# Eight more slots for split weights in the space of the tap matrices, and another order in the chain of the layer norms

## The chip, the cores and the metric

The kernel runs on the 8 cores of one Trainium2 chip, one program on each core with its own 128 tokens. The metric is device microseconds of the slowest core. Times are compared as medians of runs.

## The reference

A decoder trunk of two layers over 1024 positions with 1024 features, all in float32. Every sub-layer is followed by `x = LayerNorm(ALPHA * x + sublayer(x))`, so there are four such norms, and a fifth one inside the convolution module:

```python
# layer 0: mixer (spatial gating and sparse attention), then a SwiGLU FFN
x = layer_norm(ALPHA * x + hybrid_mixer(x, ...), ...)                       # projection w_out ends it
x = layer_norm(ALPHA * x + (silu(x @ w_gate) * (x @ w_up)) @ w_down, ...)   # 2816 hidden features
# layer 1: convolution module, then a SwiGLU FFN
h = x @ w_in + b_in
h = h[..., :C] * sigmoid(h[..., C:])
h = depthwise_causal_conv(h, dw_w, width=31) + dw_b
h = silu(layer_norm(h, ...))
x = layer_norm(ALPHA * x + h @ w_out + b_out, ...)
x = layer_norm(ALPHA * x + swiglu(x, ...), ...)
```

## The kernel before

**Work and its split.** Features lie on the 128 partitions, tokens along the free axis: 160 tokens per core (128 of its own and a halo of 32) up to the convolution, 128 after it. Features come in 8 tiles (KT), the hidden features of an FFN in 22 (FT). Each weight tile of 128x1024 float32 is a chunk of one stream (STREAM, lines 88 to 98; 191 chunks). SyncE loads a chunk into one of nine raw buffers (four w_raw, five late_raw once attention is over). ScalarE makes its high part (`copy` into w_hi or late_hi, line 389), VectorE its low part (raw minus high, as bf16, line 398). TensorE multiplies the high part with the activations' high and low parts in one pass (line 629) and the low part with a bf16 copy of the activations (line 636). The pair of high and low part lies in a slot: six slots (SLOTS), and a seventh (LATE_SLOTS) after attention.

**Who orders it.** `plan_stream` (lines 131 to 180) gives each chunk its raw buffer and its slot in turn, with the semaphore and the value at which the slot was last used up. A chunk's load waits until the low part of the chunk that had the same raw buffer is done, nine chunks earlier; ScalarE's copy waits until TensorE has used the slot, seven chunks earlier. How far ahead of TensorE's step s both engines split is a number per step, `linear_ahead` (lines 408 to 427), counted in chunks of the stream. It begins seven chunks ahead of the first step of a stage and rises by PACE per step. `upto(n, engine)` makes all splits up to chunk n. In the convolution the number is `conv_ahead` (six conv_out chunks by the end), and at each norm `BEHIND`.

**The stages around the change.** In `outputs(name)` of the projections w_out, down0, conv_out and down1 the eight output tiles m are added to `res` by VectorE (line 1480 or 1483, then 1485 or 1488); with tile 0 a shift is taken off (1422), and each further tile is prepared (1494). ScalarE squares each tile (1142), TensorE sums tiles and squares over the features by multiplying with a matrix of 1/1024 (`norm_share`, line 780, and `norm_squares`, lines 789, 791, 794), and VectorE first adds the squares of tiles 0 to 5 into sq_sum (1430). VectorE also makes the low parts that `linear_ahead` asks for ahead of each tile. `linear` of conv_out takes six tiles at once; then come `norm_shift`, tile 6, the shares of tiles 0 to 4 each followed by `stay_busy` (eight small bf16 products, line 505, that keep TensorE occupied), and tile 7.

The norm's chain (`norm`, lines 1144 and 1433): ScalarE copies the mean out of PSUM (1147), then squares it into rstd (1148); VectorE centers tile 0 (1440), takes the variance (1456), centers tiles 1 to 3; ScalarE takes the root (1150), VectorE the reciprocal (1460), and then for each tile VectorE scales (1445), ScalarE writes the high part of the result and the result (1161, 1162), VectorE the low part (1451), GpSimd the bf16 copy (1595).

Norms are numbered e: 0 after w_out, 1 after down0, 2 in the convolution module, 3 after conv_out, 4 after down1. In the convolution part of the 31 taps of each of the 8 channel tiles is done by TensorE with diagonal matrices (`taps(c)`, line 827; matrices of tiles 1, 2, 5, 6 in one region, those of 0, 3, 4 and later 7 in another), the rest by VectorE (1511 to 1527). Ahead of the squares of tile 6 in norm 2 ScalarE loads the table of the root (1125).

In an FFN the hidden tile f takes gate and up (two steps): ScalarE copies (1209), VectorE adds (1565), ScalarE silu (1215), VectorE multiplies (1573), and every second f ScalarE and VectorE make the parts (1220, 1221, 1560). The order written out for f = 21 on VectorE is: sum, product, the splits asked for, then the low part of tiles 20 and 21. The first two tiles of a down projection are taken together.

## Time and profile before

| what | us |
|---|---|
| median of 3 runs | 586.47 (584.74 to 599.45) |
| the profiled execution, its own time | 585.28 |
| its span, slowest core (first to last instruction) | 582.5 |
| spans of the eight cores | 579.7 to 582.5 |
| mean granted TensorE clock of the slowest core | 0.960 |

Rows of a timeline read: start in us from the span's start, duration in us (of all instructions of the row from the first start to the last end), engine, line, operation, output and inputs, how many, and in brackets how long the engine sat idle before it and what ended that. Rows of the windows read: stretch, its length, busy time and instructions of each engine, the granted TensorE clock as a share of full speed, busy share of the DMA engines, GB/s. Rows of the chain: start, duration, engine, what it writes, line.

### The profile page before, as it was taken

Reading aid. Unit: us, or ns where it says so; the run is one execution under the profiler, and the core shown is the slowest. Engines: PE = TensorE matmul, PEld = TensorE weight load, DVE = VectorE, ACT = ScalarE, POOL = GpSimd, SP = SyncE. Lnnn points to the kernel's source line nnn. Section 1 sums busy time; section 2 is a strip of 40 time slices with the busy share of each in tenths; the row PEclk is TensorE's granted clock in tenths of the full one; section 3 lists DMA queues with packets and bytes.
Section 4 is the critical chain, followed back from the end, with each engine's and each line's share of the span. In section 5 each row is a group of like instructions: output and inputs, shape, how many; then the busy total and the mean of one; then the engine's idle time right before and its main releaser. Section 6 shows DMA issues by size and latency. Waiting matters only on the chain.

```text
span 582.5 us, 11679 instructions; the slowest of 8 cores (579.7 to 582.5 us)
## 1 busy us (share of the span) xinstructions
PE 523.5 (90%) x4436; PEld 459.9 (79%) x4436; DVE 446.2 (77%) x902; ACT 370.6 (64%) x699; POOL 59.8 (10%) x120
## 2 busy tenths in 40 slices
PE   5999999969888997999998997899798699997994
PEld 3657897746566686999998997898788699997993
DVE  2654403586887588899996997799986889999695
ACT  3453414578667656798885857624437589898773
POOL 5100000231000170200005001002001010000000
PEclk8799999999998998999999998999899799999898
DMA  8880466788121086599998794352441639999961
GB/s 236 227 280 1 146 128 132 163 143 232 38 55 55 1 250 221 160 299 339 330 301 249 230 321 160 109 167 88 145 145 38 181 113 311 338 343 308 324 183 36
DMA packets 39843, 109.61 MB, mean 188 GB/s; under 512 B 3667, under 2 KB 14803, under 8 KB 39619
## 3 DMA queue, kind: packets, MB, share of 16 engines
q1 hardware_dynamic: 39040, 106.41, 60.1%
q0 software_dynamic: 640, 2.09, 1.4%
q8 instruction: 35, 0.57, 0.4%
q10 hardware_dynamic: 108, 0.38, 0.2%
q14 instruction: 20, 0.16, 0.1%
HBM read 108.26 MB, written 0.60 MB: 187 GB/s over the span
## 4 chain that ended last, share of the span: by engine, by line
PE 55%; DVE 25%; issue 9%; ACT 7%; DMA 3%; SPq 0%; POOL 0%; DVEq 0%; ACTq 0%
PE ps L629 19%; PE ps L636 9%; DVE w_lo L398 8%; PE ps L537 5%; PE ps L563 4%; PE ps L827 3%; PE ps L742 3%; ACT w_hi L389 3%; PE ps L545 2%; PE ps L728 2%; PE ps L569 2%; DMA w_raw<-in_x_t 2%; DMA w_raw<-in_weights 1%; DVE late_lo L398 1%; PE ps L587 1%
## 5 line engine op out<-in xcount | busy, mean ns | idle before, releaser
L398 DVE TENSOR_TENSOR w_lo<-w_raw,w_hi 128x1024 bf16<-128x1024 f32 x81 | 98.5, 1233 | 18.8 <-ACT w_hi L389 18.4
L389 ACT CAST w_hi<-w_raw 128x1024 fp32r<-128x1024 f32 (+1 forms) x85 | 86.4, 1035 | 13.4 <-DMA w_raw<-in_weights 8.6
L398 DVE TENSOR_TENSOR w_lo<-late_raw,w_hi 128x1024 bf16<-128x1024 f32 x75 | 90.9, 1222 | 4.8 <-ACT w_hi L389 4.6
L629 PE MATMUL ps<-act_r,w_hi 128*128 128x320 f32 (+1 forms) x480 | 86.7, 321 | 3.1 <-DVE q_f L1291 2.0
L389 ACT CAST w_hi<-late_raw 128x1024 fp32r<-128x1024 f32 x75 | 77.3, 1041 | 4.4 <-PE ps L636 4.4
L629 PEld LDWEIGHTS ps<-act_r,w_hi 128*128 128x128 f32 (+1 forms) x480 | 72.2, 190 | 4.2 <-DVE q_f L1291 2.4
L629 PE MATMUL ps<-act_r_m,w_hi 128*128 128x256 f32 x352 | 53.8, 294 | 2.0 <-DVE act_r_m L1451 2.0
L629 PE MATMUL ps<-h_r,w_hi 128*128 128x320 f32 (+1 forms) x304 | 48.1, 310 | 5.1 <-ACT w_hi L389 4.4
L629 PEld LDWEIGHTS ps<-h_r,w_hi 128*128 128x128 f32 x304 | 43.8, 199 | 6.4 <-ACT w_hi L389 5.4
L629 PEld LDWEIGHTS ps<-act_r_m,w_hi 128*128 128x128 f32 x352 | 46.6, 193 | 2.5 <-issue 2.3
L636 PE MATMUL ps<-act_b,w_lo 128*128 128x160 bf16 (+1 forms) x480 | 42.4, 234 | 2.7 <-DVE w_lo L398 2.7
L1664 POOL TENSOR_SCALAR_AFFINE_SELECT diag<-cols 128x512 f32<-128x512 f32 (+1 forms) x36 | 27.1, 791 | 163.8 <-PE ps L636 70.7
L636 PEld LDWEIGHTS ps<-act_b,w_lo 128*128 128x128 bf16 (+1 forms) x480 | 32.0, 98 | 8.4 <-DVE w_lo L398 3.2
L827 PE MATMUL ps<-conv_x,diag 128*128 128x128 f32 x274 | 34.9, 290 | 4.2 <-issue 4.2
L537 PE MATMUL ps<-x_r,w_hi 128*128 128x512 f32 (+1 forms) x128 | 33.7, 418 | 5.3 <-DVE x_r L395 3.1
L827 PEld LDWEIGHTS ps<-conv_x,diag 128*128 128x128 f32 x274 | 33.9, 205 | 4.6 <-issue 4.5
L537 PEld LDWEIGHTS ps<-x_r,w_hi 128*128 128x128 f32 x128 | 25.0, 205 | 15.1 <-DVE x_r L395 6.9
L742 PE MATMUL ps<-probs_t,v_sel_win 128*64 128x128 f32 x256 | 24.1, 295 | 5.8 <-ACT probs_t L1082 3.1
L505 PE MATMUL ps<-ident_b 128*128 128x128 bf16 x272 | 23.0, 247 | 5.6 <-DVE rstd L1456 2.7
L1142 ACT ACTIVATE square<-res 128x160 f32<-128x160 f32 (+1 forms) x32 | 10.3, 323 | 27.3 <-DVE res L1488 20.5
L636 PE MATMUL ps<-act_b_m,w_lo 128*128 128x128 bf16 x352 | 26.4, 221 | 0.0
L505 PEld LDWEIGHTS ps<-ident_b 128*128 128x128 bf16 x272 | 20.2, 113 | 7.7 <-DVE rstd L1456 3.7
(244 smaller groups left out, 1021.0 us busy)
## 6 DMA issues: line engine op xcount, KB each, us to landing
w_raw<-in_weights SPq DMA_DIRECT2D x94, 512.0 KB, 6.3
late_raw<-in_weights SPq DMA_DIRECT2D x88, 512.0 KB, 6.6
w_raw<-in_x_t SPq DMA_DIRECT2D x8, 512.0 KB, 5.9
nbias<-bias_scratch SPq DMA_DIRECT2D x6, 512.0 KB, 13.1
w<-in_w SPq DMA_DIRECT2D x1, 1024.0 KB, 10.1
nbias_late<-bias_scratch SPq DMA_DIRECT2D x2, 512.0 KB, 18.4
nbias<-bias_scratch SPq DMA_DIRECT2D x8, 112.0 KB, 9.3
res<-in_x_own POOLq DMA_DIRECT2D x1, 640.0 KB, 8.6
```

What stands on the lines that cost most here:

```text
L389: nc.scalar.copy(out, raw).then_inc(hi_done, 1)
L398: e.tensor_tensor(lo_part(c, 0, c.cols), raw, hi_part(c, 0, c.cols), ALU.subtract).then_inc(c.lo[0], 1)
L505: nc.tensor.matmul(ps[:, b, 0:P], ident_b[:], ident_b[:], start=True, stop=True)
L537: nc.tensor.matmul(ps[:, banks[h], 0:n], hi_part(c, k * P, (k + 1) * P), x_r[:, x, k, t0 + h * n:t0 + (h + 1) * n], start=(k == 0 and x == ...
L545: last = nc.tensor.matmul(ps[:, banks[h], 0:n], lo_part(c, k * P, (k + 1) * P), x_b[:, k, t0 + h * n:t0 + (h + 1) * n], start=False, stop= ...
L563: nc.tensor.matmul(out, x_r[:, x, k, t * P:(t + 1) * P], hi_part(c, *cut), start=(k == 0 and x == 0), stop=False)
L569: last = nc.tensor.matmul(out, x_b[:, k, t * P:(t + 1) * P], lo_part(c, *cut), start=False, stop=(k == KT - 1))
L629: nc.tensor.matmul(ps[0:m, b, 0:2 * t], hi_part(c, o_, o_ + m), x(k)[0], start=(k == 0), stop=False)
L636: last = nc.tensor.matmul(ps[0:m, b, 0:t], lo_part(c, o_, o_ + m), x(k)[1], start=False, stop=(k == tiles - 1))
L742: last = nc.tensor.matmul(ps[at % 2 * DH:(at % 2 + 1) * DH, b, 0:P], v, probs_t[0:w, gi % 3, j * P:(j + 1) * P], start=(at < 2), stop=(at ...
L827: last = nc.tensor.matmul(taps_sum(c), diag[c][:, j, :], conv_x[:, c, CONV_W - 1 - j:CONV_W - 1 - j + TM], start=(j == 0), stop=(j == PE_T ...
L1664: last = nc.gpsimd.affine_select(out=diag[c][:, at:at + n, :], in_=cols[:, t0:t0 + n].unsqueeze(2).broadcast_to([P, n, P]), compare_op=ALU ...
```

## The change

Three parts.

Slots: eight more slots are laid over the diagonal matrices, five over those of tiles 1, 2, 5 and 6 (free after the taps of tile 6, value KT-1 of taps_full) and three over those of tiles 0, 3, 4 and 7 (free after the taps of tile 7). From chunk conv_out 7 on, fifteen slots are used in turn. The number of raw buffers stays nine.

Split plan: ScalarE splits up to ten chunks of the conv_out and gate1 stages after the square of tile 5 in norm 2 and up to twelve after that of tile 6. For conv_out `linear_ahead` is 12 chunks for tiles 0 to 5, 13 and 15 for tiles 6 and 7 (before: 7, 7, 7, 8, 9, 10, 11, 12). Worked through the planner's recurrence, the steps of gate1 and up1 are one chunk further ahead than before, up1 21 the same, down1 0 to 5 two or three further. On VectorE `held` limits the splits ahead of the last output tiles, and the rest come after tile 7, ahead of the norm: one split in w_out (before: ahead of tile 6), one in down0 (before: three ahead of tile 7, now two), one in conv_out (the 13th chunk), none in down1.

Norm's chain: ScalarE squares the mean ahead of copying it; VectorE takes the variance ahead of centering tile 0, then centers tiles 0 to 2. VectorE adds the squares of tiles 0 to 4 alone; TensorE takes the squares of tiles 5 and 6 as products of their own.

```diff
+TAP_SLOTS = (5, 3)
...
+    last_slot += [(sems["taps_full"], KT - 1)] * TAP_SLOTS[0] + [(sems["taps_full"], KT)] * TAP_SLOTS[1]
+    deep = WEIGHTS.index(("conv_out", 0)) + SLOTS + LATE_SLOTS
...
+    turn = (deep - early) % len(late_slots)
+    deep_slots = list(range(SLOTS + LATE_SLOTS, SLOTS + LATE_SLOTS + sum(TAP_SLOTS))) + late_slots[turn:] + late_slots[:turn]
...
+            if weights >= deep:
+                c.slot = deep_slots[(weights - deep) % len(deep_slots)]
...
+        if name == "conv_out":
+            paced = after(("conv_out", 0), (11, 12, 14)[max(i - (KT - 3), 0)])
         linear_ahead.append(int(paced))
...
-            pe.wait_ge(ln_sqsum, (KT - 3) * (e + 1))
+            pe.wait_ge(ln_sqsum, (KT - 4) * (e + 1))
             nc.tensor.matmul(ps[:, 7, 0:t], mean_w[:], sq_sum[:, 0:t], start=True, stop=False)
-            pe.wait_ge(ln_sq, KT * e + KT - 1)
-            nc.tensor.matmul(ps[:, 7, 0:t], mean_w[:], square[:, KT - 2, 0:t], start=False, stop=False)
+            for k in (KT - 3, KT - 2):
+                pe.wait_ge(ln_sq, KT * e + k + 1)
+                nc.tensor.matmul(ps[:, 7, 0:t], mean_w[:], square[:, k, 0:t], start=False, stop=False)
             norm_share(e, KT - 1)
...
             act.wait_ge(ln_sums, 2 * e + 1)
+            nc.scalar.activation(rstd[:, 0:t], ps[:, 6, 0:t], ACT.Square).then_inc(ln_mean, 1)
             nc.scalar.copy(mean[:, 0:t], ps[:, 6, 0:t]).then_inc(ln_mean, 1)
-            nc.scalar.activation(rstd[:, 0:t], ps[:, 6, 0:t], ACT.Square).then_inc(ln_mean, 1)
...
                 norm_square(2, KT - 3)
+                upto(after(("conv_out", 0), SLOTS + LATE_SLOTS + 2), act)
                 norm_square(2, KT - 2)
+                upto(after(("conv_out", 0), SLOTS + LATE_SLOTS + 4), act)
                 norm_square(2, KT - 1)
...
-            centered(0)
-
-            dve.wait_ge(ln_mean, 2 * e + 2)
             dve.wait_ge(ln_sums, 2 * e + 2)
             nc.vector.tensor_tensor(rstd[:, 0:t], ps[:, 7, 0:t], rstd[:, 0:t], ALU.subtract).then_inc(ln_var, 1)
-            for k in range(1, 4):
+            dve.wait_ge(ln_mean, 2 * e + 2)
+            for k in range(3):
                 centered(k)
...
+            held = linear_ahead[STEP[name, KT - 3]] if name.endswith("_out") else linear_ahead[STEP[name, KT - 1]] - (name == "down0")
             for m in range(KT):
-                upto(linear_ahead[STEP[name, m]], dve)
+                upto(min(linear_ahead[STEP[name, m]], held), dve)
...
-                if m >= 3:
+                if 3 <= m < KT - 1:
                     square_sum(e, m - 2)
+            upto(min(linear_ahead[STEP[name, KT - 1]], held + 1), dve)
             norm(e)
```

## Rows read from the trace of the kernel before

**Rows 1.** The page's part 1: busy time, share of the span, instructions.
```profile
PE 523.5 (90%) x4436; PEld 459.9 (79%) x4436; DVE 446.2 (77%) x902; ACT 370.6 (64%) x699; POOL 59.8 (10%) x120
```

**Rows 2.** The chain in order of time, between conv_out and gate1.
```profile
463.14 1.98 ACT w_hi L389 x2
...
471.79 2.46 DVE w_lo L398 x3
```

**Rows 3.** Timeline of the last norm (e = 4), after output tile 7.
```profile
572.46 0.29 DVE L1488 TENSOR_TENSOR res<-res,ps 128x128 f32<-128x128 f32 x1
572.66 0.28 DVE L1430 TENSOR_TENSOR sq_sum<-sq_sum,square 128x128 f32<-128x128 f32 x1
...
573.10 0.46 PE L789 MATMUL ps<-sq_sum,mean_w 128*128 128x128 f32 x2 [0.50 <-DVE sq_sum L1430]
...
573.62 0.39 PE L780 MATMUL ps<-res,mean_w 128*128 128x128 f32 x2
...
574.04 0.27 ACT L1147 COPY mean<-ps 128x128 f32<-128x128 f32 x1 [0.95 <-PE ps L780]
...
574.54 0.28 DVE L1456 TENSOR_TENSOR rstd<-ps,rstd 128x128 f32<-128x128 f32 x1
```

**Rows 4.** Timeline of w_out: split ahead of tile 6, tile 7, variance (e = 0).
```profile
221.14 1.22 DVE L398 TENSOR_TENSOR w_lo<-late_raw,w_hi 128x1024 bf16<-128x1024 f32 x1
...
223.69 0.32 DVE L1488 TENSOR_TENSOR res<-res,ps 128x160 f32<-128x160 f32 x1
...
226.04 0.32 DVE L1456 TENSOR_TENSOR rstd<-ps,rstd 128x160 f32<-128x160 f32 x1
```

**Rows 5.** Timeline of down0: tile 7 and variance (e = 1).
```profile
351.33 0.32 DVE L1488 TENSOR_TENSOR res<-res,ps 128x160 f32<-128x160 f32 x1
...
353.69 0.32 DVE L1456 TENSOR_TENSOR rstd<-ps,rstd 128x160 f32<-128x160 f32 x1
```

**Rows 6.** Timeline of norm 2, from TensorE's small products to the first output tile.
```profile
430.79 1.95 PE L505 MATMUL ps<-ident_b 128*128 128x128 bf16 x32
...
432.42 0.31 ACT L1142 ACTIVATE square<-conv_y 128x128 f32<-128x128 f32 x1 [4.64 <-DVE conv_y L1527]
...
434.18 0.28 DVE L1456 TENSOR_TENSOR rstd<-ps,rstd 128x128 f32<-128x128 f32 x1
...
434.92 1.28 ACT L1161 ACT_TABLE_LOAD   x1
...
436.30 0.49 ACT L1161 ACTIVATE act_r_m<-conv_y,cols 128x128 fp32r<-128x128 f32 x1
```

**Rows 7.** Timeline of conv_out and the norm after it (e = 3).
```profile
443.54 1.23 DVE L398 TENSOR_TENSOR w_lo<-w_raw,w_hi 128x1024 bf16<-128x1024 f32 x1 [0.47 <-ACT w_hi L389]
...
445.28 1.50 PE L636 MATMUL ps<-act_b_m,w_lo 128*128 128x128 bf16 x24
...
455.29 2.06 PE L629 MATMUL ps<-act_r_m,w_hi 128*128 128x256 f32 x8
...
457.81 0.35 DVE L1485 SCALAR_TENSOR_TENSOR res<-ps,cols,res 128x128 f32<-128x128 f32 x1
...
458.48 1.22 DVE L398 TENSOR_TENSOR w_lo<-late_raw,w_hi 128x1024 bf16<-128x1024 f32 x1
...
459.94 0.35 DVE L1485 SCALAR_TENSOR_TENSOR res<-ps,cols,res 128x128 f32<-128x128 f32 x1
...
462.51 0.28 DVE L1456 TENSOR_TENSOR rstd<-ps,rstd 128x128 f32<-128x128 f32 x1
```

**Rows 8.** Windows of 1 us: the one in which the clock falls.
```profile
454.00:455.00 1.00, 1.00 (x7) 0.94 (x8) 1.00 (x3) 1.00 (x2) 0.00 (x0) 0.56 0.77 119
```

**Rows 9.** Timeline of the start of down1.
```profile
540.95 2.36 DVE L398 TENSOR_TENSOR w_lo<-late_raw,w_hi 128x1024 bf16<-128x1024 f32 x2 [1.72 <-ACT w_hi L389]
...
543.23 0.41 DVE L1560 TENSOR_TENSOR h_r<-h_f,h_r 128x256 fp32r<-128x256 f32 x1
...
544.62 2.63 PE L636 MATMUL ps<-h_b,w_lo 128*128 128x128 bf16 x44
```

More of the change, by code:

```diff
@@ L286, in build @@
     rstd = over("rstd", [P, TX])
+    upper_hi, o, n = sb("upper_hi", [P, TAP_SLOTS[0], CHUNK], F32R, region[0])
+    upper_lo, o, n = sb("upper_lo", [P, TAP_SLOTS[0], CHUNK], BF16, o + n)
+    upper_end = o + n
     diag = {c: over(f"diag_{c}", [P, PE_TAPS[c], P]) for c in (1, 2, 5, 6)}
-    assert region[0] <= nc.sbuf_usable_end
+    assert upper_end <= region[0] <= nc.sbuf_usable_end
+    lower_hi, o, n = sb("lower_hi", [P, TAP_SLOTS[1], CHUNK], F32R, vgm_o)
+    lower_lo, o, n = sb("lower_lo", [P, TAP_SLOTS[1], CHUNK], BF16, o + n)
+    assert o + n <= x_o
     region[0] = vgm_o
@@ L332, in build @@
     chunks = plan_stream({"raw_in": raw_in, "hi_done": hi_done, "lo_dve": lo_dve, "lo_pool": lo_pool,
-                          "kv_full": kv_full, "vt_full": vt_full, "gv_full": gv_full, "lin_full": lin_full})
+                          "taps_full": taps_full, "kv_full": kv_full, "vt_full": vt_full, "gv_full": gv_full, "lin_full": lin_full})
     ordered = [chunks[item] for item in STREAM]
@@ L366, in hi_part @@
     def hi_part(c, n0, n1):
+        at = c.slot - SLOTS - LATE_SLOTS
+        if at >= 0:
+            return upper_hi[:, at, n0:n1] if at < TAP_SLOTS[0] else lower_hi[:, at - TAP_SLOTS[0], n0:n1]
         return w_hi[:, c.slot, n0:n1] if c.slot < SLOTS else late_hi[:, c.slot - SLOTS, n0:n1]
     def lo_part(c, n0, n1):
+        at = c.slot - SLOTS - LATE_SLOTS
+        if at >= 0:
+            return upper_lo[:, at, n0:n1] if at < TAP_SLOTS[0] else lower_lo[:, at - TAP_SLOTS[0], n0:n1]
         return w_lo[:, c.slot, n0:n1] if c.slot < SLOTS else late_lo[:, c.slot - SLOTS, n0:n1]
@@ L1428, in square_sum @@
             if k > 1:
-                dve.wait_ge(ln_sqsum, (KT - 3) * e + k - 1)
+                dve.wait_ge(ln_sqsum, (KT - 4) * e + k - 1)
             nc.vector.tensor_tensor(sq_sum[:, 0:t], square[:, 0, 0:t] if k == 1 else sq_sum[:, 0:t], square[:, k, 0:t],
@@ L1464, in norm @@
                     scaled(k)
-                if k + 4 < KT:
-                    centered(k + 4)
+                if k + 3 < KT:
+                    centered(k + 3)
                 if k >= 2 and e < 4:
@@ L1548, in vector_program @@
                     upto(conv_ahead(c, 4), dve)
-                    if c >= 3:
+                    if 3 <= c < KT - 1:
                         square_sum(2, c - 2)
```

## The prediction

> **What bounds the kernel now.** I read the busy times first: TensorE is busy for 523.5 of 582.5 us, VectorE for 446.2, and no engine is full [rows 1]. A mean says little, so I took the chain of waits in order of time next. It runs through TensorE in the FFN of layer 0 and through both down projections. It leaves TensorE between stages: at conv_out, at the norms, and where gate1 begins. There it stands on ScalarE's and VectorE's splits, such as 1.98 us of two copies in norm 3 and 2.46 us of three low parts behind it [rows 2]. The change works in those places only, so I took the timeline around each norm, then windows for the clock.
>
> Two things are to be seen. Behind the last output tile each norm spends about 2 us before the variance: 572.46 to 574.54 in norm 4 [rows 3], 223.69 to 226.04 in norm 0 [rows 4], 351.33 to 353.69 in norm 1 [rows 5]. And in conv_out VectorE takes 2.13 us per tile from tile 3 on, a split in each (457.81 to 459.94), while TensorE waits [rows 7].
>
> **The change part by part.** All sums are made against the profiled execution's 585.28 us (span 582.5 and 2.8 around it); the median of the runs shown, 586.47, is 1.2 above.
>
> *Norm 4, after down1.* Before: tile 7 ends at 572.75, then VectorE adds a square (1430), TensorE starts on sq_sum at 573.10, and takes the sum of tile 7 at 573.62, so a pair of products every 0.26; the mean leaves at 574.04, the variance begins at 574.54 [rows 3]. Now sq_sum and the squares of tiles 5 and 6 are ready earlier, and TensorE does them (three pairs, 0.8 us) beside tile 7. Behind 572.75 come a hand-over of 0.1, the pair of tile 7 (0.4 to its end) and ScalarE's square (0.3): the variance begins at 573.7. The added pair costs nothing here, as TensorE had nothing but waiting; without that cover it costs 0.26. Three centerings instead of four stand before the reciprocal, beside ScalarE's root. **-0.85.**
>
> *Norm 0, after w_out.* The split at 221.14 leaves the way of tile 6, 1.14 us on VectorE; TensorE was far ahead and doesn't bind. Tile 7 ends at 222.87 instead of 224.01. The split then fills VectorE until 224.0, while TensorE and ScalarE need till about 223.9 for sums and square. Variance at 224.05 instead of 226.04 [rows 4]. **-2.0.** What is late next is the split itself: a longer one would hold the variance. Its load is asked for 1.7 us later, into DMA queues that still have work.
>
> *Norm 1, after down0.* Tile 7 waits for TensorE either way and ends at 351.65. The split behind it ends at 352.75; variance there instead of 353.69 [rows 5]. **-0.95**; if the moved split weren't hidden at all it would give 1.1 back.
>
> *Norm 2.* TensorE runs 32 small products until 432.74 [rows 6] and begins the sums only then, one pair more than before (+0.26), against 0.3 saved in the order of ScalarE and VectorE. **-0.1.** ScalarE has new work ahead of the square at 432.42: four copies of 1.0 us behind the square of tile 5 (three wait for the taps of tile 6, done at 424.9), until 427.9; the root's table and its dummy, 1.5; the square of tile 6; two copies until 431.7. That leaves 0.7 of room in the 4.64 idle before [rows 6]. For these copies the chunks must have landed; by the order of low parts the last of their raw buffers comes free about 422, and a load takes some 6 us, so about 428 for a copy due at 431.
>
> The table load lasts 1.28 us and the next activation starts 0.10 after it, 436.30 [rows 6]. The Trainium skill, "ScalarE: Activation LUTs", section "What ACT_TABLE_LOAD costs", puts every switch of the set at 2.66 us, load and drain. By that page the two copies would end after 432.42 and the square of tile 7 come about 0.5 late, an estimate from its figure: norm 2 at +0.4 instead of -0.1. By that row it doesn't, and I go by the row.
>
> *conv_out and norm 3: where both signs lie.* VectorE now makes six low parts in a row ahead of tile 0: from 443.07 (the 0.47 of waiting for ScalarE goes) at 1.14 each (two take 2.36) [rows 7, 9] until 449.9. Tile 0's sum is done at 450.5, before it was done while TensorE still worked on the other five. TensorE ends its six tiles at 446.78 as before [rows 7] and so is idle for 3.8 us. The shift's round (TensorE, ScalarE, VectorE) puts tile 1 at 451.9. From there a tile takes 2.13-1.14 = 1.0, no split between: tile 7 begins at 457.85, ends at 458.5, against 460.29. That is VectorE's own price, -1.8.
> TensorE has to follow. At full clock: tile 6, 8 and 8 products, 1.1 and 0.5 (a third of 1.50); a share and its eight small products 0.7 (0.23, and a quarter of 1.95), five of them; tile 7, 1.6. From 451.1 on, and with the share of tile 4 not before 455.5: ready at 457.8, just in time. At half clock (8 products take 2.06 [rows 7], the clock at 0.56 when they start [rows 8]) it is 3.1 + 7.1 + 3.1 from 451.1, so 464.4. In the profile the clock fell in the pauses of this very stage [rows 8], with less idling than 3.8 us in one piece. So I expect it to fall and to come back before tile 7: ready at 460.0, tile 7 ends at 460.7. Bounds 458.5 and 465.1.
> Behind tile 7 the squares of tiles 5 and 6 are late candidates too: ScalarE copies chunks 13 to 15 there (3 us). I take 1.25 to the variance: 461.95 against 462.51, **-0.55**. ScalarE's two copies behind the root vanish from norm 3 [rows 2]: they ended 0.4 after VectorE's first scaled tile. **-0.4**. Of the three splits behind norm 3 one was made before it, and that one returns after gate1's first sum: **0** for VectorE, which sets gate1's pace. Together -0.95; ends -3.1 (full clock) and +4.8 (half clock to the end).
>
> *The slots themselves.* They are needed for the early copies, since seven slots don't hold twelve chunks. They don't deepen the loads: nine raw buffers stay, and a load still waits for the low part nine chunks before. In gate1 one chunk more is ahead, at unchanged pace. At the start of down1 this counts: VectorE makes one split instead of two (1.14) ahead of the parts of hidden tiles 20 and 21, which began at 543.23 behind the two of 540.95 [rows 9], and TensorE's first tile finds its chunks 1 to 4 us earlier. Its products with low parts began at 544.62 and can begin at 543.0. The new pauses (until 540.9 for the last copy, then for the parts) may halve the clock in them, which takes up to 2.2 back (44 products in 2.63 [rows 9]). Ends -1.6 and +0.6, I take **-0.6**.
>
> Sum: -0.85-2.0-0.95-0.1-0.95-0.6 = -5.45. 585.28-5.45 = **579.8 us**.
>
> **The rivals.**
> *The clock holds:* TensorE stays at full speed through conv_out and down1: -0.85-2.0-0.95-0.1-3.1-1.6 = -8.6, 576.7. For it: VectorE's part of the sum needs nothing else. Against: 3.8 us of idling.
> *The norms give half:* the variance was bound by another path than the one shortened (the square of tile 7, TensorE's order, the moved splits not hidden). Then norms 0, 1 and 4 give 1.9 instead of 3.8, and the rest stays: 581.7; with conv_out at its middle to +0.5, 583. For it: four engines' hand-overs of 0.1 each which I only estimate.
> *The slots do nothing:* the copies come at no better time, since VectorE's low parts and nine raw buffers set everything; conv_out, norm 3 and down1 unchanged: -3.9, 581.4. For it: the number of loads in flight is the same.
> *Slower:* VectorE's block ahead of tile 0 starves TensorE, the clock stays at half through tile 7, and the shares with their small products, not VectorE, set the stage: +4.8 there, +0.6 in down1, against -3.9 from norms 0, 1, 2 and 4. That is +1.5, 586.8. It decides if half clock lasts from 449 past 460. For it: the product bound above. Against: in the profile the clock was back at full some us after work resumed.
>
> **How the numbers follow.** Forecast 0.48, clock holds 0.14, norms give half 0.20, slots do nothing 0.10, slower 0.08. The run-to-run spread of undisturbed runs (584.74 to 586.47) adds about 1 us on each side. The range 575.7 to 586.5 leaves out parts of the first and the last rival. A change of 2%, 11.7 us, is about what a measurement of this kernel tells from no change; faster than 573.6 needs more than the best rival gives: 0.04. Slower than 597 needs a stall that no row shows: 0.02. Within: 0.94.
>
> **What would show it.** Right: from the end of tile 7 to the variance 1.0 to 1.2 us in norms 0, 1 and 4; no split between tiles 6 and 7 of w_out; six low parts in a row from about 443 (less 3 us inherited from norms 0 and 1), then tiles 1.0 apart; a stretch at clock 0.5 in conv_out that ends before tile 7; no copy of ScalarE in norm 3; gate1 at the same 3.0 us per hidden tile; one low part ahead of the last parts at down1. Wrong: a variance that still starts 2 us after tile 7 (norms); TensorE ready for tile 7 before 458 or after 462 of the old time (clock); the square of tile 7 in norm 2 held by copies; DMA waits on ScalarE that were absent before; w_out's variance held by the moved split.

## The result, and the profile after

The changed kernel runs in 583.1 us (median of 14 runs, 579.93 to 619.23) against 586.48 for the kernel before (14 runs): ratio 0.9941, 95% interval 0.9923 to 0.9959. That is 3.4 us less. Three of the 14 runs of the kernel before and two of those of the changed kernel were slow ones, more than 12 us above the median, and the ratio leaves them out. The forecast was 579.8, so 5.45 less than the 585.28 of the profile; the profiled execution of after took 582.27, which is 3.0 less. Of the seven terms norm 0 came as forecast, and norms 1, 2 and 4 within 0.25; conv_out gave 0.9 more than forecast, and gate1 and the start of down1 each took 0.9 more.

The cores of the changed kernel, from the page of the cores:

```profile
core 2: 576.5 us, clock 0.976
core 3: 578.5 us, clock 0.967
...
core 5: 580.5 us, clock 0.969
core 6: 575.3 us, clock 0.973
```

I cut every core's trace at the same instructions and took the median of each stretch over the eight cores. Most parts have the same length on seven or eight cores within a few hundredths of a us, far better than the time of a run. Where the clock fell on some of the cores they do not, and there the median hides the spread: conv_out's tiles 0 to 7 take 9.4 to 9.7 on six cores of the changed kernel, 11.0 on core 3 and 8.6 on core 5, and in the kernel before norm 3 and down1's stretch from the last parts to tile 0 differ by up to 0.7 and 1.1 between cores. Before and after are the kernels; a stretch runs from or to the last addition of a tile's sum.

| stretch | before | after | change | forecast |
|---|---|---|---|---|
| w_out: tile 0 to end of tile 7 | 19.02 | 17.88 | -1.14 | |
| norm 0: end of tile 7 to variance | 2.15 | 1.26 | -0.89 | -2.0 with the row above |
| norm 1: the same | 2.04 | 1.34 | -0.70 | -0.95 |
| norm 2: last channel tile to variance | 1.80 | 1.53 | -0.27 | -0.1 |
| conv_out: first product to sum of tile 0 | 7.08 | 12.19 | +5.11 | |
| conv_out: tile 0 to end of tile 7 | 15.29 | 9.65 | -5.64 | |
| norm 3: end of tile 7 to variance | 2.01 | 1.05 | -0.96 | |
| norm 3: variance to first product of gate1 | 4.13 | 3.74 | -0.39 | -0.95 for these four |
| gate1: first product to first sum | 8.47 | 7.64 | -0.83 | |
| gate1 and up1: sums of hidden tiles 0 to 21 | 63.03 | 64.72 | +1.69 | 0 for these two |
| down1: sum of tile 21 to the last parts | 5.09 | 3.95 | -1.14 | |
| down1: last parts to tile 0 | 2.93 | 4.85 | +1.92 | |
| down1: tile 0 to end of tile 7 | 26.36 | 25.89 | -0.47 | -0.6 for these three |
| norm 4: end of tile 7 to variance | 1.80 | 1.10 | -0.70 | -0.85 |

The changes add up to -4.4, and the median core ends 4.8 earlier (581.85 to 577.08). The slowest core, which is the metric, ends only 2.0 earlier in the profile (582.5 to 580.5): core 5 lost 1.5 at the start of gate0 and 1.6 in norm 2 to a halved clock (below). It also came to the first tile of w_out 2.0 later than in the profile of before, ahead of everything that the change touches: the cores get there between 203.0 and 207.1 us in this profile, between 204.6 and 206.3 in that of before.

The *norm after down1* (norm 4), the end of the kernel, on core 5 (timeline; columns as in the rows of before):

```profile
571.01 0.39 PE L801 MATMUL ps<-res,mean_w 128*128 128x128 f32 x2
571.23 0.39 PE L810 MATMUL ps<-sq_sum,mean_w 128*128 128x128 f32 x2
571.25 0.29 DVE L1511 TENSOR_TENSOR res<-res,ps 128x128 f32<-128x128 f32 x1
571.46 0.61 PE L813 MATMUL ps<-square,mean_w 128*128 128x128 f32 x4
...
571.90 0.39 PE L801 MATMUL ps<-res,mean_w 128*128 128x128 f32 x2
572.13 0.39 PE L816 MATMUL ps<-square,mean_w 128*128 128x128 f32 x2
572.33 0.28 ACT L1169 ACTIVATE rstd<-ps 128x128 f32<-128x128 f32 x1 [0.44 <-PE ps L801]
...
572.64 0.29 DVE L1477 TENSOR_TENSOR rstd<-ps,rstd 128x128 f32<-128x128 f32 x1 [1.10 <-ACT rstd L1169]
```

Against [rows 3]: TensorE no longer waits for VectorE's square sum. But tile 7 ends at 571.54, and its share starts at 571.90 only, since TensorE came out of tile 7's own products at 571.01 and works without a pause through the share of tile 6, sq_sum and the two squares, 0.22 each. I had put these three pairs wholly beside tile 7; one of them is not.

*Norm 0* on the same core, against [rows 4]: the split is behind tile 7 now, ends at 225.75, and the variance follows at 225.88 (forecast: both at once).

```profile
224.29 0.32 DVE L1511 TENSOR_TENSOR res<-res,ps 128x160 f32<-128x160 f32 x1
...
224.53 1.22 DVE L417 TENSOR_TENSOR w_lo<-late_raw,w_hi 128x1024 bf16<-128x1024 f32 x1
...
225.88 0.33 DVE L1477 TENSOR_TENSOR rstd<-ps,rstd 128x160 f32<-128x160 f32 x1
```

*conv_out*, core 2, against [rows 7]. Six low parts stand in a row (the last five to 446.0), TensorE idles for 3.72, and then tiles come 0.98 apart (448.71, 449.69) without a split between:

```profile
439.12 1.21 DVE L417 TENSOR_TENSOR w_lo<-w_raw,w_hi 128x1024 bf16<-128x1024 f32 x1
...
441.39 4.62 DVE L417 TENSOR_TENSOR upper_lo<-late_raw,upper_hi 128x1024 bf16<-128x1024 f32 x4
...
446.65 0.80 PE L793 MATMUL ps<-res,mean_w 128*128 128x128 f32 x2 [3.72 <-DVE res L1508]
...
447.80 0.29 DVE L1446 TENSOR_TENSOR res<-res,shift 128x128 f32<-128x128 f32 x1 [1.20 <-ACT shift L1154]
...
448.71 0.35 DVE L1508 SCALAR_TENSOR_TENSOR res<-ps,cols,res 128x128 f32<-128x128 f32 x1
...
449.69 0.35 DVE L1508 SCALAR_TENSOR_TENSOR res<-ps,cols,res 128x128 f32<-128x128 f32 x1
...
455.00 0.29 DVE L1506 TENSOR_TENSOR res<-res,ps 128x128 f32<-128x128 f32 x1 [0.64 <-PE ps L657]
```

The windows of 1 us of the same core show the clock: half from about 446.2 to 449.6, back at full long before tile 7, which then waited 0.64 for TensorE. The other cores idle for the same 3.72 us, and their clocks differ: six of the eight cores are at half for 3.4 us as here, core 3 for 6.9, where tile 7 waits 2.19 for TensorE, and core 5 not at all, where it waits 0.12.

```profile
446.00:447.00 1.00, 0.35 (x1) 0.35 (x2) 0.56 (x3) 0.00 (x0) 0.00 (x0) 0.60 1.03 352
447.00:448.00 1.00, 1.00 (x6) 1.00 (x6) 0.20 (x1) 0.28 (x1) 0.00 (x0) 0.50 1.09 279
...
449.00:450.00 1.00, 1.00 (x11) 0.99 (x11) 0.86 (x5) 0.31 (x1) 0.00 (x0) 0.70 0.82 229
450.00:451.00 1.00, 1.00 (x17) 0.98 (x15) 0.86 (x5) 0.31 (x1) 0.00 (x0) 1.00 1.06 320
```

*gate1 and down1*, core 2. In the first hidden tile the added split waits 0.45 for a copy that ScalarE makes behind its copy of the sums, and ScalarE's silu stands behind that copy too. In down1, against [rows 9], one low part stands ahead of the parts as forecast (535.63), but three stand between the parts and the sum of tile 0 (541.31), with 0.70 of waiting for ScalarE, whose copies come behind the root's table:

```profile
467.90 1.05 ACT L408 CAST w_hi<-w_raw 128x1024 fp32r<-128x1024 f32 x1
...
468.97 1.28 ACT L1239 ACT_TABLE_LOAD   x1
468.98 1.23 DVE L417 TENSOR_TENSOR w_lo<-w_raw,w_hi 128x1024 bf16<-128x1024 f32 x1 [0.45 <-ACT w_hi L408]
...
535.63 1.23 DVE L417 TENSOR_TENSOR lower_lo<-late_raw,lower_hi 128x1024 bf16<-128x1024 f32 x1 [1.72 <-ACT lower_hi L408]
...
536.77 0.42 DVE L1584 TENSOR_TENSOR h_r<-h_f,h_r 128x256 fp32r<-128x256 f32 x1
537.11 1.22 DVE L417 TENSOR_TENSOR lower_lo<-w_raw,lower_hi 128x1024 bf16<-128x1024 f32 x1
...
537.84 4.01 PE L657 MATMUL ps<-h_b,upper_lo 128*128 128x128 bf16 x40
...
539.03 1.23 DVE L417 TENSOR_TENSOR lower_lo<-w_raw,lower_hi 128x1024 bf16<-128x1024 f32 x1 [0.70 <-ACT lower_hi L408]
540.17 1.22 DVE L417 TENSOR_TENSOR w_lo<-w_raw,w_hi 128x1024 bf16<-128x1024 f32 x1
541.31 0.28 DVE L1503 SCALAR_TENSOR_TENSOR res<-res,ps 128x128 f32<-128x128 f32 x1
```

### The profile page after: what moved, and what is told of

It is laid out like the page before. It is cut to its first block, busy times and chain, and to the rows that moved or that the text cites. A ratio compares the mean times of both kernels' runs of the same rounds, so it can differ in the third digit from the quotient of the medians.

```text
span 580.5 us, 11689 instructions; the slowest of 8 cores (575.3 to 580.5 us)
## 1 busy us (share of the span) xinstructions
PE 520.9 (90%) x4446; PEld 457.7 (79%) x4446; DVE 445.5 (77%) x897; ACT 370.5 (64%) x699; POOL 59.8 (10%) x120
## 4 chain that ended last, share of the span: by engine, by line
PE 54%; DVE 25%; issue 9%; ACT 8%; DMA 3%; SPq 0%; POOL 0%; ACTq 0%; DVEq 0%
PE ps L650 18%; PE ps L657 9%; DVE w_lo L417 5%; PE ps L558 5%; PE ps L584 4%; PE ps L849 3%; PE ps L763 3%; DVE upper_lo L417 3%; PE ps L566 2%; PE ps L749 2%; ACT w_hi L408 2%; PE ps L590 2%; DMA w_raw<-in_x_t 2%; DMA w_raw<-in_weights 1%; PE ps L608 1%
## 5 line engine op out<-in xcount | busy, mean ns | idle before, releaser
L417 DVE TENSOR_TENSOR w_lo<-w_raw,w_hi 128x1024 bf16<-128x1024 f32 x66 | 80.6, 1236 | 20.1 <-ACT w_hi L408 19.9
L408 ACT CAST w_hi<-w_raw 128x1024 fp32r<-128x1024 f32 (+1 forms) x70 | 71.1, 1034 | 11.2 <-DMA w_raw<-in_weights 6.3
L417 DVE TENSOR_TENSOR w_lo<-late_raw,w_hi 128x1024 bf16<-128x1024 f32 x57 | 68.9, 1222 | 3.1 <-ACT w_hi L408 2.9
L408 ACT CAST w_hi<-late_raw 128x1024 fp32r<-128x1024 f32 x57 | 58.6, 1042 | 4.4 <-PE ps L657 4.4
L1688 POOL TENSOR_SCALAR_AFFINE_SELECT diag<-cols 128x512 f32<-128x512 f32 (+1 forms) x36 | 27.1, 791 | 162.9 <-PE ps L657 72.3
L558 PEld LDWEIGHTS ps<-x_r,w_hi 128*128 128x128 f32 x128 | 26.2, 213 | 13.3 <-DVE x_r L414 4.7
L650 PE MATMUL ps<-h_r,w_hi 128*128 128x320 f32 (+1 forms) x200 | 31.4, 306 | 1.7 <-ACT w_hi L408 1.0
L650 PE MATMUL ps<-act_r_m,w_hi 128*128 128x256 f32 x192 | 28.9, 291 | 1.8 <-DVE sum_f L1589 0.9
L650 PEld LDWEIGHTS ps<-h_r,w_hi 128*128 128x128 f32 x200 | 28.6, 188 | 2.2 <-ACT w_hi L408 1.3
L650 PEld LDWEIGHTS ps<-act_r_m,w_hi 128*128 128x128 f32 x192 | 24.9, 190 | 2.4 <-DVE sum_f L1589 1.1
L526 PEld LDWEIGHTS ps<-ident_b 128*128 128x128 bf16 x272 | 17.9, 104 | 11.0 <-DVE rstd L1477 3.0
L749 PE MATMUL ps<-ident,probs 128*128 128x128 f32 (+1 forms) x138 | 24.2, 293 | 2.1 <-DVE probs L1366 2.0
```

What stands on the lines that cost most here:

```text
L408: nc.scalar.copy(out, raw).then_inc(hi_done, 1)
L417: e.tensor_tensor(lo_part(c, 0, c.cols), raw, hi_part(c, 0, c.cols), ALU.subtract).then_inc(c.lo[0], 1)
L526: nc.tensor.matmul(ps[:, b, 0:P], ident_b[:], ident_b[:], start=True, stop=True)
L558: nc.tensor.matmul(ps[:, banks[h], 0:n], hi_part(c, k * P, (k + 1) * P), x_r[:, x, k, t0 + h * n:t0 + (h + 1) * n], start=(k == 0 and x == ...
L650: nc.tensor.matmul(ps[0:m, b, 0:2 * t], hi_part(c, o_, o_ + m), x(k)[0], start=(k == 0), stop=False)
L749: last = nc.tensor.transpose(ps[0:w, b, j * P:(j + 1) * P], probs[:, u % 2, c0:c0 + w], ident[:])
```

## The experiments

### The two parts alone

`norms_only` is the kernel before with the norm chain, the square sums and `held`, but with seven slots and the old plan. All edits here are shown against the changed kernel, and this one and the next in their main lines only:

```diff
-TAP_SLOTS = (5, 3)
...
-            if weights >= deep:
-                c.slot = deep_slots[(weights - deep) % len(deep_slots)]
...
-            paced = after(("conv_out", 0), (11, 12, 14)[max(i - (KT - 3), 0)])
```

> The kernel before with the norm chain of the change (order of square and copy, three centerings, the square of tile 5 summed by TensorE, the splits held behind tile 7), but seven slots and the old split plan in conv_out. Theory 'the norms carry it': tile 7 to variance goes from 2.0 to 1.3 us in norms 1 and 4, w_out ends 1.1 and its variance 1.9 us earlier, norm 3 about 0.7 earlier; together 3.5 to 4 us below the kernel before on each core, ratio 0.993 to 0.995, about as fast as the changed kernel. Rival 'the slots carry it': at most 1 us below the kernel before, ratio above 0.998.

Measured: 581.93 us, ratio 0.9912 (0.9881 to 0.9943). Norms 1 and 4 go to 1.34 and 1.09, w_out to 17.89, all as in the changed kernel. Here `held` moves one split of conv_out behind tile 7 and one behind norm 3: tile 0 to 7 takes 13.85 and not 15.29, and gate1's first sum comes 1.1 later.

`slots_only` is the changed kernel with the norm chain, square sums and the splits of w_out and down0 of before:

```diff
-            held = linear_ahead[STEP[name, KT - 3]] if name.endswith("_out") else linear_ahead[STEP[name, KT - 1]] - (name == "down0")
+            held = linear_ahead[STEP[name, KT - 3]] if name == "conv_out" else len(ordered)
...
```

> The changed kernel with the norm chain, the sum of squares and the splits of w_out and down0 as they were before; the fifteen slots and the split plan of conv_out stay. Theory 'the norms carry it': norms 0, 1 and 4 as before (2.0 us from tile 7 to variance), conv_out and norm 3 about 1.4 us shorter, the first hidden tile of gate1 1.7 longer, down1's first tile 1.9 later behind parts that come 1.1 earlier: 0 to 1 us below the kernel before, ratio 0.998 to 1.000. Rival 'the slots carry it': 2.5 us or more below it, ratio 0.996 or less.

Measured: 587.16 us, ratio 1.0002 (0.9984 to 1.0020). conv_out and norm 3 gain 0.64 (+5.11, -5.14, -0.22, -0.39), not the 1.4 expected, gate1 gives back 0.86, down1 0.31. The norms carry the whole gain; the slots as planned are worth nothing that these runs can tell from nothing. The interval of `norms_only` overlaps that of the changed kernel, so neither of the two is shown to be the faster.

### The two edits within the norm

`sums_back` puts the square of tile 5 back to VectorE, `order_back` puts the copy of the mean and the centering of tile 0 back in front:

```diff
 sums_back
-            pe.wait_ge(ln_sqsum, (KT - 4) * (e + 1))
+            pe.wait_ge(ln_sqsum, (KT - 3) * (e + 1))
...
-            for k in (KT - 3, KT - 2):
-                pe.wait_ge(ln_sq, KT * e + k + 1)
-                nc.tensor.matmul(ps[:, 7, 0:t], mean_w[:], square[:, k, 0:t], start=False, stop=False)
+            pe.wait_ge(ln_sq, KT * e + KT - 1)
+            nc.tensor.matmul(ps[:, 7, 0:t], mean_w[:], square[:, KT - 2, 0:t], start=False, stop=False)
 order_back
+            nc.scalar.copy(mean[:, 0:t], ps[:, 6, 0:t]).then_inc(ln_mean, 1)
             nc.scalar.activation(rstd[:, 0:t], ps[:, 6, 0:t], ACT.Square).then_inc(ln_mean, 1)
-            nc.scalar.copy(mean[:, 0:t], ps[:, 6, 0:t]).then_inc(ln_mean, 1)
...
```

> The changed kernel, but VectorE again adds the squares of tiles 0 to 5 and TensorE takes only that of tile 6 by itself. If this sum stood on the way to the variance, tile 7 to variance goes from 1.1 (norm 4) and 1.3 (norms 0 and 1) back by 0.3 to 0.6 us. If the order of ScalarE's square and copy gave it all, the distance stays within 0.1.

> The changed kernel, but ScalarE copies the mean ahead of squaring it and VectorE centers tile 0 ahead of the variance, as before. If the order stood on the way, tile 7 to variance goes back by 0.3 us (one copy of 0.27) in norms 0, 1 and 4, and the two parts add up to the 0.7 to 0.9 that the change gave. If it was free, the distance stays within 0.1.

Measured, tile 7 to variance in norms 0, 1, 3 and 4: with the changed kernel 1.26, 1.34, 1.05, 1.10; `sums_back` 1.81, 1.81, 1.60, 1.60 (+0.47 to +0.55); `order_back` 1.49, 1.56, 1.25, 1.29 (+0.19 to +0.23). In norms 1 and 4 the two add up to 0.69, the 0.70 that the change gave. In `sums_back` the idle time that went is back, norm 4 on core 2, with the 0.49 in brackets:

```profile
572.11 0.28 DVE L1453 TENSOR_TENSOR sq_sum<-sq_sum,square 128x128 f32<-128x128 f32 x1
...
572.54 0.46 PE L810 MATMUL ps<-sq_sum,mean_w 128*128 128x128 f32 x2 [0.49 <-DVE sq_sum L1453]
...
573.79 0.29 DVE L1476 TENSOR_TENSOR rstd<-ps,rstd 128x128 f32<-128x128 f32 x1 [1.40 <-ACT rstd L1168]
```

### Is it the clock?

`busy_gaps` fills TensorE's pauses with small products whose result nobody reads:

```diff
+                if items[0] == ("down1", 0) and k in (FT - 4, FT - 2):
+                    stay_busy(7, 24 if k == FT - 4 else 12)
...
                 linear(*((name, m) for m in range(first)))
+                if name == "conv_out":
+                    stay_busy(7, 7 * BUSY)
...
                     pe.wait_ge(*step)
-                    stay_busy(7, BUSY)
+                    stay_busy(7, BUSY + BUSY // 2)
```

> The changed kernel with small bf16 products in TensorE's pauses: 24 and 12 at the start of down1 (ahead of hidden tiles 18 and 20, where it idles 1.81 and 0.98 us), 56 after conv_out's first six tiles (idle for 3.7), and 12 instead of 8 at each of the four waits in norms 0 to 3. Nothing that is waited for comes earlier. Theory 'the pauses cost by the clock they bring': in down1 the 44 products with low parts take 2.6 us and not 4.5, so parts to tile 0 goes from 4.85 to about 3.0; in conv_out tile 6's products are ready earlier but tiles 1.0 apart stay VectorE's, so at most 0.6 less there; the 1.5 us slips at the start of gate0 and of the convolution are absent on all eight cores; slowest core 2 to 3.5 below the changed kernel. Rival 'the pauses themselves are the cost and low clock hides in VectorE's pace': parts to tile 0 stays within 0.5 of 4.85 and the time within 0.5.

Measured: 581.74 us, ratio 0.9917 (0.9888 to 0.9945). At gate0 and at the convolution no core slips. In the profiles of the ten kernels without the added products (before and changed among them) 34 of 160 starts of these two stages (eight cores, two stages each) took 1.5 us longer at half clock; in the four with them, 0 of 64. conv_out and norm 3 gain 0.56. One expectation missed, and it is the useful one: at the start of down1 the clock is at 1.00 from the first added product on (on cores 2, 3 and 6 after 3.4 us at half ahead of it), 40 low-part products take 2.41 and not 4.01, and parts to tile 0 takes its 4.85 all the same, with TensorE waiting 1.01 for the sum. Core 2:

```profile
536.83 2.41 PE L659 MATMUL ps<-h_b,upper_lo 128*128 128x128 bf16 x40
...
538.68 1.22 DVE L417 TENSOR_TENSOR w_lo<-w_raw,w_hi 128x1024 bf16<-128x1024 f32 x1
...
539.82 0.28 DVE L1507 SCALAR_TENSOR_TENSOR res<-res,ps 128x128 f32<-128x128 f32 x1
540.13 0.29 DVE L1515 TENSOR_TENSOR res<-res,ps 128x128 f32<-128x128 f32 x1
540.47 0.49 PE L795 MATMUL ps<-res,mean_w 128*128 128x128 f32 x2 [1.01 <-DVE res L1515]
```

So my theory that the halved clock costs the 1.92 us falls: VectorE's splits take just as long. The profile of the changed kernel says the same by itself, once its cores are compared. On cores 0, 1, 5 and 6 the 40 products ran at full clock in 2.41, on the others they took 4.01 to 4.49, and from the last parts to tile 0 it is 4.85 on all eight. Core 0 of the changed kernel:

```profile
535.64 0.41 DVE L1584 TENSOR_TENSOR h_r<-h_f,h_r 128x256 fp32r<-128x256 f32 x1
...
536.71 2.41 PE L657 MATMUL ps<-h_b,upper_lo 128*128 128x128 bf16 x40
...
540.49 0.29 DVE L1511 TENSOR_TENSOR res<-res,ps 128x128 f32<-128x128 f32 x1
```

A halved clock that lasts is not free, though: on cores 3 and 7, where the products took 4.49, tiles 0 to 7 of down1 take 27.1 and 27.0, not 25.9. The time as a whole is 1.4 below the changed kernel by the medians (ratios 0.9917 and 0.9941, with overlapping intervals), 0.5 on the median core of the profiles and 1.9 on the slowest (578.6 and 580.5), all under the 2 to 3.5 expected.

### down1's start

`down1_order` takes away what TensorE's two pauses wait for:

```diff
-                upto(linear_ahead[STEP[f"gate{layer}", f]], act)
+                upto(linear_ahead[STEP[f"gate{layer}", f]] + (layer == 1 and f == FT - 1), act)
...
+                if f == FT - 1 and layer:
+                    parts(f - 1)
                 upto(linear_ahead[STEP[f"up{layer}", f]], dve)
```

> The changed kernel, but at hidden tile 21 of layer 1 VectorE makes the low part of tiles 20 and 21 ahead of the split, and ScalarE copies one chunk (the one that down1's hidden tile 18 waits for) in its 1.52 us pause ahead of the silu. Theory 'the two pauses of down1 are this copy and these parts': the first goes (-1.8), the second shrinks to about 0.5, so from the sum of tile 21 to tile 0 of down1 it takes 1.5 to 2.4 us less by the pauses, and up to 1.9 more less if the clock then stays at full. Rival 'the load sets it' (the copied chunk lands only then): within 0.5 of the changed kernel.

Measured: both pauses shrink (the copy's to nothing, the parts' to 0.66), the parts come 2.4 earlier, and tile 0 only 0.9, as all four splits now stand behind the parts. TensorE then idles 2.96 in one piece (core 2, until 543.62), the clock halves afterwards, and tile 7 ends 0.65 later than in the changed kernel. On core 4 the clock held, tiles 0 to 7 take 25.9 and not 27.4 to 27.5 as on the others, and the 0.9 is kept. A wait was only moved, to a worse place.

`down1_tile0` lets VectorE take the sum of tile 0 ahead of the low parts of chunks 7 and 8:

```diff
-                upto(min(linear_ahead[STEP[name, m]], held), dve)
+                ahead = min(linear_ahead[STEP[name, m]], held)
+                upto(min(ahead, after(("down1", 6))) if name == "down1" and m == 0 else ahead, dve)
...
                 ins.then_inc(sum_done, 1)
+                if name == "down1" and m == 0:
+                    upto(ahead, dve)
```

> The changed kernel, but at down1 VectorE makes only the low part of chunk 6 ahead of the sum of tile 0, and those of chunks 7 and 8 right behind it. busy_gaps showed that at full clock (44 products in 2.4 us, done at 539.4 on core 2) tile 0 still waited for VectorE. Theory 'two bounds of one length, TensorE at half clock and VectorE's two added splits': with VectorE's alone taken away the shares' first product still waits for the 44 products at half clock, so tile 0's sum is up to 1.5 us earlier but tile 7 ends within 0.3. Rival 'VectorE's splits alone set it': tile 7 ends 1.0 us or more earlier.

Measured: both for tile 0, on different cores of one run. On cores 0 to 3 the clock held through the same two pauses (1.82 and 0.97), parts to tile 0 takes 2.8, and tile 7 ends 1.7 earlier. On cores 4 to 7 it fell, and parts to tile 0 takes 4.4 on three of them and 3.5 on core 7, where it came back sooner. What the edit does to tile 7 there can't be read: from about 551 on the clock of these four cores stood at 0.81, and tiles 0 to 7 took 29.6 to 30.0 and not 26.2 (last section). The 40 products with low parts on core 0 and on core 4, with what VectorE then does:

```profile
537.11 2.41 PE L657 MATMUL ps<-h_b,upper_lo 128*128 128x128 bf16 x40
...
538.55 0.29 DVE L1504 SCALAR_TENSOR_TENSOR res<-res,ps 128x128 f32<-128x128 f32 x1 [0.94 <-PE ps L657]
...
539.16 4.49 PE L657 MATMUL ps<-h_b,upper_lo 128*128 128x128 bf16 x40
...
541.77 0.29 DVE L1504 SCALAR_TENSOR_TENSOR res<-res,ps 128x128 f32<-128x128 f32 x1 [2.54 <-PE ps L657]
```

With that, all four cases are measured for the stretch from the last parts to tile 0. With the splits ahead of the sum it takes 4.85, at half clock and at full clock. With two of them behind it, it takes 3.5 to 4.4 at half clock and 2.8 at full. VectorE's splits are the longer bound and TensorE at half clock the next one close behind: mending the clock alone gives nothing, the splits alone 0.4 to 1.3, both 2.0.

### conv_out and gate1

`tile0_early` makes four of the six low parts ahead of tile 0 and two behind its sum:

```diff
-            paced = after(("conv_out", 0), (11, 12, 14)[max(i - (KT - 3), 0)])
+            paced = after(("conv_out", 0), (11, 12, 14)[max(i - (KT - 3), 0)] if i else 9)
...
                 ins.then_inc(sum_done, 1)
+                if name == "conv_out" and m == 0:
+                    upto(linear_ahead[STEP[name, 1]], dve)
```

> The changed kernel, but in conv_out VectorE takes the sum of tile 0 after four of its six low parts and makes the other two while TensorE and ScalarE make the shift. Theory 'the row of splits costs only by the round of the shift behind it': from conv_out's first product to tile 1 about 1.2 us less (the 1.20 idle ahead of the shift's subtraction goes), TensorE's pause shrinks from 3.7 to 1.4 us and tile 7 ends 1.0 to 1.4 earlier. Rival 'TensorE sets the pace behind the pause (half clock)': tile 7 ends within 0.3 of the changed kernel's.

Measured: tile 0 comes 2.27 earlier, tile 0 to 7 takes 0.25 more, so tile 7 ends 2.0 earlier; norm 3's variance is 0.48 further behind it; net -1.5 on the median core. Tile 7's gain is more than expected, half a us of it goes back in the norm.

`gate1_copy` makes the copy that gate1's first split waits for at the end of norm 3:

```diff
-                upto(after(BEHIND[e], AT_ONCE - 1 + LATE_SLOTS), act)
+                upto(after(BEHIND[e], AT_ONCE - 1 + LATE_SLOTS + (e == 3)), act)
```

> The changed kernel, but ScalarE makes the copy of the chunk that the plan added for gate1's first step at the end of norm 3, in its 2.5 us of idling, not behind the copy of the first sums. Theory 'VectorE stood on this copy': the first hidden tile of gate1 takes 4.1 us instead of 4.6 and all 22 are 0.45 shorter. Rival 'the added split itself is the cost': no change, as the row of splits sets VectorE's pace.

Measured: the 22 hidden tiles take 63.79 and not 64.72, -0.93 on all eight cores. The wait of 0.45 was half of it; the other half is the silu, which no longer stands behind the copy on ScalarE. The one run as a whole took 584.07. Five of its eight cores slipped at gate0, and cores 0 and 1 ran the end of the kernel at 0.81 (last section).

### Together, and the loads

`no_slots` is `norms_only` with 12 instead of 8 small products at each wait of norms 0 to 3. `best` joins `busy_gaps` (24 products in conv_out), `tile0_early`, `down1_tile0` and `gate1_copy`. `best_half` is `best` with half of each load left out in layer 1's FFN:

```diff
+        if c.item[0] in ("gate1", "up1", "down1"):
+            src, dst = src[:, 0:CHUNK // 2], dst[:, 0:CHUNK // 2]
```

> All that gained, together: the changed kernel with the small products of busy_gaps (24 and not 56 in conv_out, whose pause is shorter now), tile 0 of conv_out after four low parts, tile 0 of down1 ahead of the low parts of chunks 7 and 8, and gate1's added copy at the end of norm 3. By the segments: conv_out and norm 3 -1.5, gate1 -0.9, down1's start -1.5, no clock slip at gate0 and the convolution (up to -1.5 on the slowest core): 4 to 5 us below the changed kernel, 578 to 579 us, ratio to the kernel before 0.985 to 0.988. Rival 'the loads are the next bound' (the DMA engines are full from 475 to 550 us, and gate1_copy and tile0_early have waits of ScalarE for loads that the changed kernel has not): the segments from gate1 to tile 7 of down1 give back 1.5 us or more, 580.5 or above.

> The kernel 'best' with only the first half of each weight chunk of layer 1's FFN loaded (the second half of the loads of gate1, up1 and down1 is left out; splits and products stay as they are). Theory 'loads are the next bound': ScalarE's waits for loads vanish and gate1 to tile 7 of down1 gets 1 us or more shorter than in 'best'. Rival 'engines set it': the same segments within 0.3.

> The kernel with the norm chain alone (seven slots, old plan), with 12 instead of 8 small products at each of the four waits in norms 0 to 3. If the slots are worth nothing even with the clock held, it runs as fast as busy_gaps, ratio about 0.991; the 1.5 us slips at gate0 and the convolution are absent on all cores, which the norm chain alone had on five cores of eight at gate0.

Measured: `best` 575.39 us, ratio 0.9804 (0.9774 to 0.9834); `best_half` 576.10, ratio 0.9812 (0.9780 to 0.9845); `no_slots` 579.22, ratio 0.9870 (0.9836 to 0.9904). In `best` every stretch from gate0 on is the same on all cores, but for 0.9 in gate1 on one and up to 0.4 in norm 2: parts to tile 0 in down1 2.81, tile 0 to 7 26.20, and the median core ends at 572.49, 4.6 below that of the changed kernel. It is faster than the 578 to 579 that I expected. The ratios of these three kernels rest on two comparable runs of the kernel before. From gate1 to tile 7 of down1 the loads are no bound: with DMA traffic at 170 GB/s, not 325 (last number of the windows from 480 to 490 below, first `best`, then `best_half`), the stretches from gate1 to tile 7 keep their length within 0.02, although ScalarE's waits for loads, 0.2 and 0.4 on core 2 of `best`, vanish.

```profile
480.00:490.00 10.00, 10.00 (x110) 9.45 (x109) 10.00 (x16) 8.86 (x18) 0.00 (x0) 1.00 0.99 325
```

```profile
480.00:490.00 10.00, 10.00 (x108) 9.58 (x109) 10.00 (x16) 9.43 (x19) 0.00 (x0) 1.00 0.57 170
```

`best` and `no_slots` ran on one chip: 575.39 against 579.22. The 3.8 us are not all the slots' and the mending's. In `no_slots` nothing keeps TensorE busy at the end of gate1 and the start of down1: on seven of its cores the clock was at half there until 1.4 to 1.7 us behind the start of the last parts, and parts to tile 0 takes 3.8 to 4.0, not the 2.8 of core 2, where it was back ahead of them. About 1 us of the 3.8 is this clock. How much of the rest the mending would give with seven slots was not tried. `no_slots` is also 2.5 faster than `busy_gaps`, where the same time was expected. The two ran on different chips, and the stretches do not bear the difference out: from w_out's first tile to the end the median core of `no_slots` takes 0.7 more.

## Why the prediction was right, and where it was not

**Right.** The norms give the gain, by the mechanism named, and the sum lies in the range. That the stretches add up to within 1.1 of the forecast (-4.4 against -5.45) is in part luck: conv_out gave 0.93 more than its term, and gate1 and down1 took 0.86 and 0.91 more than theirs. Norm 0: -2.03 against -2.0. Norm 3's -0.4 from ScalarE's vanished copies: -0.39. The rival that the norms give half is out: norms 0, 1 and 4 give 3.4 of the 3.8, and `sums_back` and `order_back` show both edits at work in norms 0, 1, 3 and 4. The clock did fall in conv_out and did come back before tile 7 on seven of eight cores. Of the signs named, the distance from tile 7 to the variance came out at 1.26, 1.34 and 1.10 in norms 0, 1 and 4, so in two of three above the 1.0 to 1.2 given.

**Norms 1 and 4: a term mis-sized.** -0.70 in each against -0.95 and -0.85. The step that failed is "The added pair costs nothing here, as TensorE had nothing but waiting". After the last output's products TensorE comes free 0.5 us before tile 7 ends, and four pairs of 0.22 don't fit in that: the share of tile 7 starts 0.36 after it and not 0.1.

**conv_out and norm 3: mis-sized, -1.88 against -0.95.** I had tile 7 end 0.4 later than before; it ended 0.5 earlier. The half clock lasted 3.4 us on most cores and not till near tile 7, so VectorE's pace of one tile in 0.98 ruled with a wait of 0.64 at tile 7. And tile 7 to variance was 1.05, not 1.25. Both ends given for this term were too wide. With the clock held (`busy_gaps`) conv_out and norm 3 give 2.4, not 3.1, in part since the variance then comes 1.53 behind tile 7. And the +4.8 for half clock to the end counts tile 7 alone: 465.1 with the 1.25 to the variance and the 0.4 of the copies makes 3.4 more than before, so the rival "slower" adds up to about 585.4 and not 586.8.

**gate1: the step "that one returns after gate1's first sum: 0 for VectorE" failed.** The first sum came 0.83 earlier, but the 22 tiles took 1.69 more, all of it in the first one, +0.86 in all. A returned split needs its copy, and ScalarE made that between the sums' copy and the silu, so VectorE waited for both. `gate1_copy` gets 0.93 of it back.

**down1: +0.31 against -0.6.** The step that failed is the one from "Its products with low parts began at 544.62 and can begin at 543.0" to an earlier tile 0. The products did begin earlier (core 2: 4.6 us behind the end of the sum of tile 21, before 6.8), but tile 0 waited for VectorE, 4.85 behind the last parts and not 2.93. I counted the low parts ahead of the parts of tiles 20 and 21 (right, -1.14) and looked for a cost in TensorE's clock. I did not count those behind the parts. My own count of the plan said "down1 0 to 5 two or three further", and each such chunk is 1.14 us of VectorE ahead of tile 0. `busy_gaps` and four cores of the changed kernel show that the clock alone is not the cost, `down1_tile0` that the splits are, with the clock as the next bound.

**The slowest core.** The sum of the stretches is -4.4, the metric -3.4 (and -2.0 in the profiled spans). Half-clock slips of 1.5 us fall on a few cores, differently in each execution, and the metric takes the worst of eight. No term of my sum held them, and the profile of before shows three at the convolution's start. The added products remove them. The cores also enter w_out up to 4.1 us apart in the profile of the changed kernel and 1.8 in that of before, which no run here explains.

**Norm 2 and the table load.** In norm 2 the table load takes 1.28 and its dummy starts 0.01 behind it; the square of tile 7 found ScalarE idle for 1.92, core 2:

```profile
423.33 1.28 ACT L1147 ACT_TABLE_LOAD   x1
424.62 0.20 ACT L1147 ACTIVATE table<-eps 128x1 f32<-128x1 f32 x1
...
424.93 1.98 ACT L408 CAST upper_hi<-late_raw 128x1024 fp32r<-128x1024 f32 x2
428.82 0.31 ACT L1164 ACTIVATE square<-conv_y 128x128 f32<-128x128 f32 x1 [1.92 <-DVE conv_y L1551]
```

The 2.66 us of the Trainium skill ("ScalarE: Activation LUTs", section "What ACT_TABLE_LOAD costs") do not show in this kernel, before or after: each of the 13 loads per core takes 1.28, the next instruction starts within 0.1 of its end, and most often the one ahead has ended 0.02 before it. Going by the row was right. My own room of 0.7 was too small as well: no copy waited for a load, and the last two ended at 426.9.

## What to carry to other kernels

Work that a deeper buffer lets an engine do earlier still stands somewhere in that engine's queue: count what the plan puts on both sides of each hand-over, behind the last critical instruction too, for every engine that takes part in it (a split is a copy on ScalarE as well). Where two bounds of nearly the same length lie side by side, removing one shows little or nothing, so test them together before calling either free; and compare the cores of one profile first, as they may already hold the case that an experiment would make. In a metric that is the slowest of eight cores, a slip of 1.5 us at one stage start in five eats into a gain that all cores have; a few small products in each pause removed the slips, at no cost that the time of the run shows.

## What the runs showed of the hardware

The granted clock does not answer alike to like idling. At the start of down1 in the changed kernel seven cores have the same two pauses of 1.8 and 1.0 us, with the same work ahead. Cores 0, 1 and 6 stayed at 1.00, cores 2 and 4 were at 0.50 for 3.4 us behind them, cores 3 and 7 for 6.8. In the one run of `down1_tile0` the same pauses left cores 0 to 3 at 1.00 and brought cores 4 to 7 to 0.50. At gate0's start in the changed kernel, core 3 fell to half for 3 us and core 2 did not, with the same products and pauses before; this is core 3:

```profile
226.00:227.00 1.00, 0.39 (x2) 0.42 (x3) 1.00 (x4) 1.00 (x4) 0.49 (x2) 0.89 0.00 0
227.00:228.00 1.00, 1.00 (x6) 1.00 (x5) 1.00 (x5) 1.00 (x4) 0.33 (x2) 0.50 0.00 0
```

Beside full and half speed the records show 0.81: in `gate1_copy` on cores 0 and 1 from 549 to the end of down1, with TensorE busy throughout, where tile 0 to 7 then took 28.8 and 29.0, not 25.9, while cores 2 and 3 were at 1.00; and in `down1_tile0` on all four cores 4 to 7 from about 551 on, to near the end, where it took 29.6 to 30.0, not 26.2. In the other twelve profiles no core shows it. What brings it on stayed open.
